# Attention values with V stationary, probabilities scaled before the transposes, a third bank for transposes

## The diff under test

The products of values take V as the stationary operand (128 keys x 64 channels of a head) and the transposed probabilities as the moving one (128 frames). Head 0 writes partitions 0 to 63 of bank 7, head 1 partitions 64 to 127, block by block in turns. So the output comes with channels on partitions; `turn_output`, `o_tok` and `read_output` are gone, and `output_hi` and `output_lo` read bank 7 itself.

Since frames no longer lie on partitions there, the inverse sums can't be applied at the output. `scaled_p` on ScalarE multiplies the rows of `p_sb` in place, between the exponentials and the transposes, and the first transposes of a tile wait for it (`p_scaled`). The blocks of the two heads alternate in `pt_sb`. A tile's groups have fixed banks: 1, 6 and, for the third, 0, the chunks' bank; that group waits for the reading of the slot's chunk. The second group is copied by ScalarE (`copy_transposes`), the others by VectorE; the semaphores of turns are split by reader. V's transposes use bank 1.

```diff
+TURN_BANKS = (1, 6, 0)
...
+class Turn:
+    def __init__(self, bank, reader, count, previous):
+        self.bank, self.reader, self.count, self.previous = bank, reader, count, previous
 def slot_turns():
-    turns = {("V", 0, a): a for a in range(VT_PARTS)}
-    n = VT_PARTS
+    turns, last, counts = {}, {}, {"dve": 0, "act": 0}
+    def turn(key, bank, reader):
+        counts[reader] += 1
+        turns[key] = Turn(bank, reader, counts[reader], last.get(bank))
+        last[bank] = turns[key]
+    for a in range(VT_PARTS):
+        turn(("V", 0, a), TURN_BANKS[a % 2], "dve")
     for m in range(SLOTS):
         if 1 <= m <= OUTS:
             for g in range(len(groups_of(m - 1))):
-                turns["P", m - 1, g] = n
-                n += 1
+                turn(("P", m - 1, g), TURN_BANKS[g], "act" if g == 1 else "dve")
         if m % OTILES in VT_SLOTS and m // OTILES + 1 < PAIRS:
-            turns["V", m // OTILES + 1, VT_SLOTS.index(m % OTILES)] = n
-            n += 1
-        if 2 <= m < OUTS + 2:
-            turns["O", m - 2] = n
-            n += 1
-    return turns, n
-TURN, TURNS = slot_turns()
+            turn(("V", m // OTILES + 1, VT_SLOTS.index(m % OTILES)), TURN_BANKS[0], "dve")
+    return turns
+TURN = slot_turns()
...
+            def bank_ready(n):
+                if n.previous is not None:
+                    pe.wait_ge(turn_read[n.previous.reader], n.previous.count)
...
                 nb = blocks_of(m % OTILES)
                 n = TURN["P", m, g]
                 blocks = groups_of(m)[g]
-                pe.wait_ge(p_done, 2 * m + 1 + blocks[-1] // nb)
-                pe.wait_ge(turn_read, n - 1)
+                if g == 0:
+                    pe.wait_ge(p_scaled, 2 * m + 2)
+                if n.bank == 0:
+                    pe.wait_ge(chunk_read, FIRST_CHUNKS + m + 2)
+                else:
+                    bank_ready(n)
                 for i, x in enumerate(blocks):
-                    h, b = x // nb, x % nb
+                    h, b = x % 2, x // 2
                     mm = pe.transpose(ps_turn(n)[:, i * P:(i + 1) * P], p_sb[h][:, b * P:(b + 1) * P], ident[:])
-                mm.then_inc(turn_done, 1)
-            def values(m, h):
+                mm.then_inc(turn_done[n.reader], 1)
+            def values(m):
                 j, t = m // OTILES, m % OTILES
-                cols = slice(h * HEAD, (h + 1) * HEAD)
                 nb = blocks_of(t)
-                if t == 0 and h == 0:
-                    pe.wait_ge(turn_read, TURN["V", j, VT_PARTS - 1] + 1)
-                if h == 0 and m > 0:
+                if t == 0:
+                    v = TURN["V", j, VT_PARTS - 1]
+                    pe.wait_ge(turn_read[v.reader], v.count)
+                if m > 0:
                     pe.wait_ge(o_read, m)
                 for b in range(nb):
-                    x = h * nb + b
-                    if b == 0 or x % 4 == 0:
-                        pe.wait_ge(turn_read, TURN["P", m, x // 4] + 1)
-                    pt = pt_sb[:, x * P:(x + 1) * P]
-                    if t < QT:
-                        mm = pe.matmul(ps_o[:, cols], pt, v_tok[j % 2][:, t + 1 - nb + b, cols], start=b == 0, stop=b == nb - 1)
-                    elif b < PAST // P:
-                        mm = pe.matmul(ps_o[0:NEW, cols], pt[:, 0:NEW], cv_sb[j % 2][:, b, cols], start=b == 0, stop=False)
-                    else:
-                        mm = pe.matmul(ps_o[0:NEW, cols], pt[0:NEW, 0:NEW], v_tok[j % 2][0:NEW, QT, cols], start=False, stop=True)
+                    if b % 2 == 0:
+                        n = TURN["P", m, b // 2]
+                        pe.wait_ge(turn_read[n.reader], n.count)
+                    for h in range(2):
+                        cols = slice(h * HEAD, (h + 1) * HEAD)
+                        pt = pt_sb[:, (2 * b + h) * P:(2 * b + h + 1) * P]
+                        if t < QT:
+                            mm = pe.matmul(ps_o[cols, :], v_tok[j % 2][:, t + 1 - nb + b, cols], pt, start=b == 0, stop=b == nb - 1)
+                        elif b < PAST // P:
+                            mm = pe.matmul(ps_o[cols, 0:NEW], cv_sb[j % 2][:, b, cols], pt[:, 0:NEW], start=b == 0, stop=False)
+                        else:
+                            mm = pe.matmul(ps_o[cols, 0:NEW], v_tok[j % 2][0:NEW, QT, cols], pt[0:NEW, 0:NEW], start=False, stop=True)
                 mm.then_inc(pv_done, 1)
-            def turn_output(m):
-                n = TURN["O", m]
-                pe.wait_ge(o_read, m + 1)
-                pe.wait_ge(turn_read, n - 1)
-                pe.transpose(ps_turn(n)[:, 0:P], o_tok[:], ident[:]).then_inc(turn_done, 1)
             for m in range(SLOTS):
                 d = FIRST_CHUNKS + m
                 if d % CH == 0:
                     tile_ready(d // CH)
                 pe.wait_ge(chunk_read, bank_free(d))
+                if 2 <= m <= OUTS + 1:
+                    n = TURN["P", m - 2, len(groups_of(m - 2)) - 1]
+                    if n.bank == 0:
+                        pe.wait_ge(turn_read[n.reader], n.count)
                 chunk_part(d // CH, d, 0, KT).then_inc(chunk_done, 1)
                 if m < OUTS:
                     scores(m)
                 if 1 <= m <= OUTS:
                     for g in range(len(groups_of(m - 1))):
                         transposes(m - 1, g)
-                    values(m - 1, 0)
-                    values(m - 1, 1)
+                    values(m - 1)
                 j, t = m // OTILES + 1, m % OTILES
                 if t in VT_SLOTS and j < PAIRS:
                     pe.wait_ge(chunk_read, pair_chunks(j) - 2 * CH)
                     turn_value(j, VT_SLOTS.index(t))
-                if 2 <= m < OUTS + 2:
-                    turn_output(m - 2)
             pe.wait_ge(s_read, 2 * OUTS)
-            pe.wait_ge(turn_read, TURNS)
             pe.wait_ge(o_read, OUTS)
             pe.wait_ge(chunk_read, CHUNKS)
...
                 nk = blocks_of(t) * P if t < QT else PAST + NEW
                 act.wait_ge(s_read, n + 1)
                 if m >= 1:
-                    act.wait_ge(turn_done, TURN["P", m - 1, len(groups_of(m - 1)) - 1] + 1)
+                    last = TURN["P", m - 1, len(groups_of(m - 1)) - 1]
+                    act.wait_ge(turn_done[last.reader], last.count)
                 c = n % 4
                 if n >= 4:
                     act.wait_ge(inv_done, n - 3)
                 act.activation(p_sb[h][0:rows, 0:nk], s_sb[h][0:rows, 0:nk], ACT.Exp, bias=nmax[0:rows, c:c + 1],
                                scale=-1.0, accum_out=rsum[0:rows, c:c + 1]).then_inc(p_done, 1)
-            def read_output(m):
-                rows = P if m % OTILES < QT else NEW
-                act.wait_ge(pv_done, 2 * m + 2)
-                act.wait_ge(inv_done, 2 * m + 2)
-                if m > 0:
-                    act.wait_ge(turn_done, TURN["O", m - 1] + 1)
-                for h in range(2):
-                    c = (2 * m + h) % 4
-                    ins = act.activation(o_tok[0:rows, h * HEAD:(h + 1) * HEAD], ps_o[0:rows, h * HEAD:(h + 1) * HEAD],
-                                         ACT.Copy, scale=rinv[0:rows, c:c + 1])
-                ins.then_inc(o_read, 1)
+            def scaled_p(m, h):
+                t, n = m % OTILES, 2 * m + h
+                rows = P if t < QT else NEW
+                nk = blocks_of(t) * P if t < QT else PAST + NEW
+                c = n % 4
+                act.wait_ge(inv_done, n + 1)
+                act.activation(p_sb[h][0:rows, 0:nk], p_sb[h][0:rows, 0:nk], ACT.Copy, scale=rinv[0:rows, c:c + 1]
+                               ).then_inc(p_scaled, 1)
+            def copy_transposes(m):
+                if len(groups_of(m)) > 1:
+                    n = TURN["P", m, 1]
+                    blocks = groups_of(m)[1]
+                    act.wait_ge(turn_done[n.reader], n.count)
+                    if m >= 1:
+                        act.wait_ge(pv_done, m)
+                    act.activation(pt_sb[:, blocks[0] * P:(blocks[-1] + 1) * P], ps_turn(n)[:, 0:len(blocks) * P], ACT.Copy
+                                   ).then_inc(turn_read[n.reader], 1)
             def output_hi(m):
                 j, t = m // OTILES, m % OTILES
                 rows = P if t < QT else NEW
-                n = TURN["O", m]
-                act.wait_ge(turn_done, n + 1)
-                act.activation(at_hi[:, j, t * P:t * P + rows], ps_turn(n)[:, 0:rows], ACT.Copy).then_inc(at_hi_done, 1)
-            for m in range(OUTS + 2):
-                if m >= 3:
-                    output_hi(m - 3)
-                if m >= 2:
-                    read_output(m - 2)
-                if m < OUTS:
-                    exponentials(m, 0)
-                    exponentials(m, 1)
+                act.wait_ge(pv_done, m + 1)
+                act.activation(at_hi[:, j, t * P:t * P + rows], ps_o[:, 0:rows], ACT.Copy).then_inc(at_hi_done, 1)
+            for m in range(OUTS):
```

(27 more changed lines are left out.)

20 lines of the change are left out of this document (9 added, 11 removed).

## The program it belongs to

```python
s = jnp.einsum('bqhd,bkhd->bhqk', q, k).astype(jnp.float32) * (HEAD_DIM ** -0.5)
rel = jnp.clip(q_pos[:, None] - k_pos[None, :], -REL_CLIP, REL_CLIP) + REL_CLIP
s = s + rel_bias[:, rel].astype(jnp.float32)[None]
s = jnp.where(k_valid[None, None, None, :], s, NEG_INF)
p = jax.nn.softmax(s, axis=-1)
return jnp.einsum('bhqk,bkhd->bqhd', p.astype(v.dtype), v)
```

## Baseline

| | us |
|---|---|
| median of 3 runs | 1678.16 (1678.14 to 1678.4) |
| the profiled execution | 1679.86 |
| its span | 1678.1 |
| TensorE busy in it | 1610.6 |
| VectorE, ScalarE, GpSimd busy | 767.6, 283.0, 558.4 |

### One profiled run, no edit

One profiled execution on the slowest core, in us unless ns is written; L12 is line 12 of the kernel. 1 busy time (PEld: TensorE's weight loads), 2 busy tenths in 40 slices (PEclk: granted clock), 3 DMA queues, 4 the chain that ended last, 5 costly groups with the idle time before them and its releaser, 6 DMA issues.

```text
span 1678.1 us, 23495 instructions
## 1 busy us (share of the span) xinstructions
PE 1610.6 (96%) x10124; PEld 1565.3 (93%) x10124; DVE 767.6 (46%) x984; ACT 283.0 (17%) x513; POOL 558.4 (33%) x282
## 2 busy tenths in 40 slices
PE   7999999999999999999999999999999999999993
PEld 7988888888999999999999999999999999999992
DVE  7655344443222116445534444344443444458556
ACT  5012222223200002122101001010010100113111
POOL 2331213122334434333433434334343343434330
PEclk9999999999999999999999999999999999999996
DMA  6300102000111114121111111111111111111102
GB/s 233 133 28 15 67 14 98 27 26 26 38 38 51 38 51 152 40 76 38 45 44 51 38 51 45 44 51 38 51 45 45 51 39 51 44 46 38 49 15 104
DMA packets 27880, 91.13 MB, mean 54 GB/s; under 512 B 4472, under 2 KB 4480, under 8 KB 27656
## 3 DMA queue, kind: packets, MB, share of 16 engines
q1 hardware_dynamic: 24904, 79.86, 15.3%
q10 hardware_dynamic: 2880, 9.84, 1.6%
HBM read 83.00 MB, written 9.83 MB: 55 GB/s over the span
## 4 chain that ended last, share of the span: by engine, by line
PE 91%; DVE 5%; issue 3%; DMA 1%; ACT 0%; SPq 0%; DVEq 0%
PE ps L515 71%; PE ps L527 4%; PE ps L529 4%; PE ps L528 4%; PE ps L661 3%; PE ps L643 2%; PE ps L620 2%; DVE pt_sb L1186 1%; DMA x_in<-xT 1%; DVE acc L1055 1%; DVE x_res L1418 1%; DVE h_lo L995 1%; DVE rms L1087 0%; DVE rms L1010 0%; PE ps L672 0%
## 5 line engine op out<-in xcount | busy, mean ns | idle before, releaser
L484 POOL TENSOR_TENSOR w_hi<-w_raw,zero 128x1024 fp32r<-128x1024 f32 x122 | 231.1, 1894 | 1057.4 <-PE ps L515 733.7
L515 PE MATMUL ps<-h_hi,w_hi 128*128 128x352 f32 x1536 | 332.8, 325 | 6.5 <-DVE gap L1009 2.9
L515 PE MATMUL ps<-h_hi,w_lo 128*128 128x352 f32 x1536 | 331.1, 323 | 0.0
L515 PE MATMUL ps<-h_lo,w_hi 128*128 128x352 f32 x1536 | 330.7, 323 | 0.0
L486 POOL TENSOR_TENSOR w_lo<-w_raw,w_hi 128x1024 fp32r<-128x1024 f32 x122 | 325.5, 2668 | 9.6
L515 PEld LDWEIGHTS ps<-h_hi,w_hi 128*128 128x128 f32 x1536 | 261.2, 189 | 9.4 <-issue 9.4
L515 PEld LDWEIGHTS ps<-h_hi,w_lo 128*128 128x128 f32 x1536 | 263.8, 188 | 0.0
L515 PEld LDWEIGHTS ps<-h_lo,w_hi 128*128 128x128 f32 x1536 | 260.8, 188 | 0.0
L1302 DVE TENSOR_TENSOR x_res<-ps,x_res 128x1056 f32<-128x1056 f32 x96 | 120.6, 1256 | 148.0 <-PE ps L515 148.0
L527 PE MATMUL ps<-h_hi,w_hi 128*128 128x352 f32 x480 | 160.0, 333 | 10.2 <-DVE w_lo L1037 8.8
L529 PE MATMUL ps<-h_hi,w_lo 128*128 128x352 f32 x480 | 154.7, 322 | 0.0
(11 more groups left out here) (170 smaller groups left out, 1777.5 us busy)
## 6 DMA issues: line engine op xcount, KB each, us to landing
w_raw<-w_stream SPq DMA_DIRECT2D x124, 512.0 KB, 3.6
x_in<-xT SPq DMA_DIRECT2D x8, 528.0 KB, 8.5
x_res<-xT ACTq DMA_DIRECT2D x8, 528.0 KB, 7.8
o_y<-x_res ACTq DMA_DIRECT2D x8, 528.0 KB, 2.9
bias_lines<-bias_line SPq DMA_DIRECT2D x1, 3072.0 KB
bias_sb<-bias_lines SPq DMA_DIRECT2D x4, 640.0 KB, 6.0
o_v<-vT SPq DMA_DIRECT2D x4, 272.0 KB, 2.1
o_k<-kT SPq DMA_DIRECT2D x4, 272.0 KB, 2.5
```

Source lines behind the costliest of these rows:

```text
L484: pool.tensor_tensor(w_hi[k][:], w_raw[k][:], zero[:].broadcast_to([P, KT * P]), ALU.add).then_inc(w_hi_done, 1)
L515: mm = pe.matmul(out[:, c, :], w, x[:, c * CW:(c + 1) * CW], start=first and n == 0, stop=last and n == 2)
```

## A guess before measuring

TensorE, busy 96% of the span and 91% of the last-ending chain, was taken as the bound. Savings over the attention slots summed to -30.9 us: 1678.2 - 30.9 = 1647.3 us, range 1643 to 1677.

## Measured

Run time went down by 1.8%.

| | kernel before | changed kernel |
|---|---|---|
| median, us (4 runs each) | 1678.28 (1678.14 to 1678.47) | 1648.66 (1647.22 to 1649.5) |
| ratio, with its 95% interval | | 0.9823 (0.9806 to 0.984) |
| span of the profiled execution | 1678.1 | 1647.5 |

The forecast was 1647.3 us, and 1647.2 for the span. 29.6 us are gone by the medians, 30.6 by the spans. The ratio's interval lies clear of 1.

A forecast was written before the change was run, and what follows sets the result against it.

The forecast's parts named there:

- The place: The change touches one stage only, the 39 attention slots; together -30.9 us.
- Two heads at once: Attention values: heads on different columns and output partitions run two at a time, 0.218 us a block from 0.44; chance 0.70.
- rival 1: Attention values: heads run one after the other, 0.436 us a block; about -2.4 us, 1675.8 us; chance 0.14.
- The pass: Attention values: 64 stationary and 128 moving columns still cost 0.109 us a pass, streaming 0.107 us, with the same count.
- Rival 2: Attention values: heads partly together, 0.03 to 0.056 us more per pair of passes, 1654 to 1661 us; 0.09 including late scaling.
- The sum by kind of slot: Attention slots: five blocks -19.0 us, four -3.1, three -2.2, two -1.3, one -0.4, decode -4.9; together -30.9.
- The copies: Transposes' copies: ScalarE's second, at most 0.72 us, ends about 1.9 us after the first transpose, wanted at 1.97; third in time.
- The new wait: ScalarE's scaling before transposes: done 6.4 us after the first transpose, 1.7 us of slack in slots of 8.1 us.
- The slower rival: Attention values: heads one after the other, each pass paying its own load, 13 to 27 us over serial; 1689 to 1703; chance 0.07.
- The estimate of 0.275 us a block: Attention values: by the skill's 2.38 times for three column tiles, 0.275 us a block instead of 0.218; 6.9 us more, 1654 us.

The follow-up runs named there:

- The runs with more passes: Changed kernel with one, then two, more ScalarE passes behind each scaling: 1649.69 us with one, 1669.16 us with two.
- the row of 2.37 us above: Values of one slot, twenty passes, in the changed kernel with both heads writing partitions 0 to 63 (same columns): 1674.75 us, one run.

## Looking back

### Why the prediction was right, point by point

**The place.** All of the gain lies in the attention stage, 31.1 us of a forecast of 30.9. That the sum comes out within 0.2 us is partly luck: its terms are off by up to 0.07 us a slot and cancel, as the list below shows. The median is 1.4 us above the forecast, which had carried over the 1.7 us between the profiled execution and the median before; after the change they are 0.8 us apart.

**Two heads at once.** The step on which everything hung was put at 0.70 from scores that run on row halves. It holds for column halves: with the same columns for both the time is 1674.75, and the forecast for heads one by one was 1675.8. Taken away one at a time, the two heads at once are worth 26.1 us, the third bank 4.6 and ScalarE's copy 2.5, together 33.2 and more than the 29.6 of the whole. If they add up, what is left of the change (the operands' swap with its changes of shape, less the output's transposes) costs some 3 to 4 us by itself; that was not run alone. The sum says much the same: rival 1, 2.4 us faster than before with some 5 us of it from the bank, would be 2 to 3 us slower without the bank.

**The pass.** 0.107 us of streaming for 128 fp32 columns (an estimate from the 0.296 us of 352 columns), loads hidden: twenty passes in 1.31 - 0.27 + 0.11 = 1.15 us with the first load, forecast 1.09 + 0.05. Rival 2 asked for at least 0.03 us more for each pair of passes; the nine steps between the ten pairs would then take 1.25 us or more, and they take 1.04.

**The sum by kind of slot,** forecast saving and the mean by which slots became shorter, from chunk to chunk: one block 0.09 and 0.12 us, two 0.32 and 0.35 (without the slot that waited for a weight tile), three 0.55 and 0.58, four 0.78 and 0.81, five 1.19 and 1.22, decode 1.2 and 1.13. The decode tile's was guessed from an upper bound, 0.056 us for a pass of 32 columns with 64 to be loaded; its row shows 16 passes in (0.67 - 0.22) = 0.45 us, two at a time, which is that value:

```profile
168.23 0.67 PE L682 MATMUL ps<-pt_sb,cv_sb 128*64 128x32 f32 x16 [0.22 <-DVE pt_sb L1206]
168.83 0.30 PE L684 MATMUL ps<-pt_sb,v_tok 32*64 32x32 f32 x4
```

**The copies.** ScalarE's copy of 128x512 takes 0.60 us, under my bound of 0.72, and is in time in every slot: no wait of TensorE ends on it.

**The new wait.** The forecast had the scaling end 6.4 us after the first transpose, with 1.7 us of slack. In the trace of the changed kernel the last scaling of tile 7's slot ends at 225.95; the transposes that start its chain began at 220.05, so that is 5.9 us, and the next begin at 227.88: 1.9 us of slack.

```profile
224.16 0.19 ACT L864 ACTIVATION_READ_ACCUMULATOR p_sb<-s_sb,nmax 128x1 f32 x1
...
224.41 1.54 ACT L873 ACTIVATE p_sb<-p_sb,rinv 128x640 f32<-128x640 f32 x2
```

Two scalings take 1.54 us and not 1.64, since they overlap by 0.1. The first begins 0.06 us after the last exponential's sum is out, where the forecast had put an output copy of 0.26 and 0.2 of handing over. The runs with more passes bear the slack out.

**What was missed.** In one slot, the eleventh, the next chunk began 0.34 us late, because its weight tile had been waiting in SyncE's queue behind the next pair's transfers. TensorE's row for it:

```profile
PE ps L536 <- POOL w_lo L495: 0.3, 1, 0.3
```

I had not asked what stands behind that queue's waits once slots get shorter. It cost 0.3 us here and 3.7 us of waiting as soon as slots got shorter still.

**The slower rival.** It fell with the row of 2.37 us above. The rule in the Trainium skill, "TensorE: Matmul & The Clock Gate", Part 3, that a weight load overlaps products only of other row groups, is not what this trace shows: with all rows and the same columns in use, passes with a 64-column load each still came 0.11 us apart. (The same Part also lets loads into a background weight buffer go ahead; no run here tells by what way they are hidden.) The estimate of 0.275 us a block from that Part's three column tiles is not borne out either: a block took 0.218 us, four passes two at a time.

### What to carry to other kernels

Where a product has only 64 output rows, make the 64-wide operand stationary and put two of them on the two halves of the output's partitions: in fp32 they run at once, for a gain of 26 of the 29.6 us here. The swap alone gains nothing: a pass cost 0.11 us with 128 stationary and 64 moving columns and 0.11 us with 64 and 128. What the new orientation can no longer do at the output (here the division by row sums) can move to an idle engine ahead of it, if the path through that engine is shorter than the loop; work that out from the trace, since it was 1.9 us of 8. After each such gain look again for the next wait of the same place: putting the next tile's scores over the copy brought two thirds as much again (19 us), for a change of order alone.

### What the runs showed of the hardware

- Products on different column halves overlap even where one head's stand ahead of the other's in the row: the overlap reached over four passes (two fp32 products). With two blocks at a time it was complete (1.33 us against 1.31 for twenty passes); with all of one head first each block beyond the second cost 0.23 us or so more (twelve passes 1.11 us against 0.88).
- Both heads read the same 128 partitions for their moving operand and load over the same partitions, and neither shows: the nine steps from the first of ten pairs to the last take 1.04 us, 0.116 apiece with the first load, where single passes come 0.11 us apart.
- After 2.0 us without work TensorE's granted clock averaged 0.57 over the next 3.9 us, and a chunk took 1.5 us longer, so this wait cost nearly twice itself. After 1.6 us it stayed at 1.00, and after 1.9 us at one place of the program it fell in eight of twelve executions (0.60 over the next 4.3 us in one of them).
